# Taken-back groups behind the 512-column groups alone, another order of the x blocks, and a transpose ahead of the last state products

## The chip, the cores and the metric

The program runs on all 8 cores of one Trainium2 chip. Each core has TensorE (PE, with its weight loads as PEld), VectorE (DVE), ScalarE (ACT), GpSimd (POOL), a SyncE queue (SP) and 16 DMA engines. The metric is the device time of one execution in microseconds, which is that of the slowest core; lower is better. Nothing is exchanged between cores: each works on the positions that it owns, and recomputes what it needs of earlier ones.

## What is computed

One layer of an inference step: a projection of x (2,048 prompt positions and 8 short sample streams of 16) whose columns go to two branches, a state-space branch and an attention branch over the 256 best keys, then an output projection and a layer norm. The part that the change touches is the first branch's convolution and its chunk states:

```python
h = jnp.einsum('bld,de->ble', x, w_in)
z_s, xbc, dtr, q, k, v, z_a, qi, ki, wi = jnp.split(h, cuts, axis=-1)
...
out = conv_b + xpad[:, 0:L] * conv_w[0]
for j in range(1, CONV_W):
    out = out + xpad[:, j:j + L] * conv_w[j]
xbc = jax.nn.silu(out)
xs, bm, cm = jnp.split(xbc, [D_SSM, D_SSM + N_SSD_GROUPS * D_STATE], axis=-1)
...
chunk_states = jnp.einsum('bcjgn,bcjgrp->bcgrpn', bm, xd * to_end[..., None])
```

`xbc` has 1,536 columns: 8 blocks of 128 for x, 2 for B and 2 for C.

## The kernel before

Four stages follow one another: `stage_project`, `stage_ssd`, `stage_attend`, `stage_out`. At the end of each all engines meet at a barrier, and the next stage's transfers are issued behind it. The change lies in `stage_project`.

A core holds 2,064 positions: 1,792 earlier ones, cut into pieces of 512, 512, 512 and 256 columns (`PRE_CUTS`), and its own 256 with 16 sample positions, a piece of 272 (`OWN_CUT`). A block is 128 columns of the weight, a *group* is one block by one piece: 24 matmuls (8 slices of the 1,024 inputs, three products of high and low parts each) into one PSUM bank. `plan_projections` lists the blocks and groups in their order. The B blocks and two of the x blocks are made early, while VectorE is busy with choosing keys, and their raw projections are spilled to DRAM: the four blocks in `SPILL`, as kind "raw". Later they are *taken back* (groups with a number of `NMADE` or more, 5 a block, 20 in all): ScalarE issues the load, and TensorE computes nothing for them. The six other x blocks are made late, and the taken-back groups are put between their groups, in the order of `SPILL`: two ahead of all (`LEAD`), then one behind each made group as long as fewer than 15 are placed, then one behind every second.

Each of these groups, made or taken back, gets a convolution, and `convs` lists them in order, 52 in all: two of C, 10 of B and 40 of x. `schedule` walks through `ORDER` for each engine. For a group i that is the n-th convolution:

- TensorE computes the group (L675), if it is a made one.
- ScalarE issues a load of a taken-back group of up to two convolutions ahead, copies the bank into the buffer `raw` (L929, or L919 to L924 for the own piece) or sets the three columns ahead of it, and applies SiLU to convolution n-1 (L989).
- VectorE convolves: one multiply and three multiply-adds on `acc` (L1073, L1076).
- TensorE transposes convolution n-3 (`turn`, L735, `LAG` = 3; pieces of earlier positions only) into one of two banks. VectorE copies a B tile out (L1289) or weights an x tile into `xw`, which has two buffers (L1293).
- TensorE multiplies convolution n-5 into the chunk state, if it is an x tile (`state`, L750). A transpose waits until the bank of the tile two before it has been read, and a product waits for its weighted tile.

Behind the last group, a loop over the last five convolutions does what is left: for each, its transpose if that is left, then its state product. ScalarE then copies the two state banks (L995), and the stage ends.

The weights of a block pass through three slots. ScalarE casts the high part (`high`, L787), GpSimd subtracts it to get the low part (L1013), both in two halves. For x blocks behind the first, `schedule` puts the cast three entries of `ORDER` ahead of the block's first group (taken-back groups count as entries), or later if the slot is still in use.

Of the kernel before, what the change touches and what calls it, by code (L numbers as in the profile page):

```python
# [82 lines left out]
class Build:  # L83


    def __init__(self, nc, ins, outs):
# [4 lines left out]
        self.v_new = nc.dram_tensor("v_new", [NT, KVG * HD], F32).ap()  # L91
        self.raw_sp = nc.dram_tensor("raw_sp", [len(SPILL), P, TOK], F32).ap()
        self.zs_sp = nc.dram_tensor("zs_sp", [DS // P, P, OWNW], F32).ap()
# [38 lines left out]

SPILL = [("B", 0), ("B", 1), ("x", 7), ("x", 3)]
OWN_BY = 12
C_AFTER = (0, 2)
OWN_FIRST = 0
# [3 lines left out]
def plan_projections():  # L142
# [23 lines left out]
    all_cuts = PRE_CUTS + [OWN_CUT]  # L166
    whole = [("K", 1), "V"] + [("raw", n) for n in range(len(SPILL))]
    done, early = 0, 0
# [20 lines left out]
    order = list(range(len(groups)))  # L189
    back = [(None,) + k + cut for k in SPILL for cut in all_cuts]  # L190
    reloads = []
# [3 lines left out]
        order.append(-len(reloads))  # L195
    for n in range(LEAD):
        reload()
    CLOSE = 3 * len(all_cuts)
    for k in [("x", i) for i in range(8) if ("x", i) not in SPILL]:
        b = block(*k)  # L200
        for cut in all_cuts:
            order.append(len(groups))
            group(b, cut)
            if own:
                order.append(len(groups))
                group(block(*own.pop(0)), OWN_CUT)
            if len(reloads) < len(back) and (len(reloads) < CLOSE or order[-1] % 2):
                reload()
    assert not own and len(reloads) == len(back)
    order = [i if i >= 0 else len(groups) - 1 - i for i in order]  # L210
# [4 lines left out]
BLOCKS, GROUPS, ORDER, NMADE = plan_projections()  # L215
# [54 lines left out]
def stage_project(nc, b):  # L270

    with ExitStack() as ctx:
        sem = semaphores(nc, ctx)
        PS, ins = b.PS, b.ins
        m = b.map("x", b.xo_end)
# [40 lines left out]
        NST, NRAW, NACC, NXW, LAG = 2, 4, 4, 2, 3  # L316
# [107 lines left out]
        convs = [i for i in ORDER if GROUPS[i][1] in ("C", "B", "x")]  # L424
        back = [i for i in ORDER if i >= NMADE]
# [4 lines left out]
        pre_of = {i: n for n, i in enumerate(pres)}  # L430
# [53 lines left out]
        def schedule(x_own, x_piece, cached, half, group, keep_keys, rows, unit, first_conv, high, silu_of, turn, state):  # L484
# [5 lines left out]
            for blk in range(NBLK):  # L490
                if SLOTS[blk][1] is None:
                    high(blk)
                elif by_act(blk):
# [2 lines left out]
                        early = ORDER[max(ORDER.index(early), ORDER.index(FIRST_USE[blk]) - 3)]  # L496
                    highs.setdefault(early, []).append(blk)
            waiting = []
            x_own()
            for i in ORDER:  # L500
                for piece in X_PIECES.get((i, 0), ()):
# [28 lines left out]
                if n is not None:  # L530
# [4 lines left out]
                        turn(convs[n - LAG])  # L535
                    if n >= LAG + 2 and convs[n - LAG - 2] in pre_of:
                        state(convs[n - LAG - 2])
            silu_of(convs[-1])
            for i in convs[-LAG - 2:]:
                if i in pre_of and i in convs[-LAG:]:  # L540
                    turn(i)
                if i in pre_of:
                    state(i)

        def nothing(*_):
            pass
# [2077 lines left out]
```

## Time and profile before

| | us |
|---|---|
| median of 3 runs | 842.09 (840.32 to 843.88) |
| the profiled execution | 839.5 |
| its span on the slowest core, core 6 | 837.7 |
| spans of cores 0, 1, 2, 3 | 835.0, 828.3, 832.6, 835.3 |
| spans of cores 4, 5, 7 | 831.1, 831.5, 832.1 |

In the slowest core TensorE is busy for 91% of the span, VectorE for 74%, ScalarE for 42% and GpSimd for 25%. Busy time of TensorE is modelled at the end of a matmul, so consecutive matmuls overlap in the records, and the time of a group is read from one start to the next. "Clock" is the share of full speed that TensorE was granted. Waits are read with their releaser: the engine and line that ended the idle time. Times of the timeline are counted from the first instruction of the core.

### The profile page before, as it was taken

How to read it: one execution, taken by the hardware profiler on the slowest of the kernel's cores; microseconds unless marked ns; L12 is line 12 of the kernel's file. 1: busy time of each engine (PE TensorE's matmuls, PEld its weight loads, DVE VectorE, ACT ScalarE, POOL GpSimd, SP SyncE). 2: the span in 40 equal slices, each digit the busy share in tenths (PEclk: the TensorE clock that was granted, in tenths of full speed). 3: DMA queues.
4: the chain of work that ended last, by engine and by line, in shares of the span. 5: the costliest groups of instructions: out<-in, count | busy, mean ns of one | idle time of the engine just before them, and what ended most of it. 6: DMA issues, size and time to landing. Idle time of an engine off the chain costs nothing. (4 is left out here: it accounts for less than half of the span.)

```text
span 837.7 us, 12031 instructions; the slowest of 8 cores (828.3 to 837.7 us)
## 1 busy us (share of the span) xinstructions
PE 759.4 (91%) x4636; PEld 661.8 (79%) x4636; DVE 618.0 (74%) x1042; ACT 353.8 (42%) x632; POOL 209.4 (25%) x150
## 2 busy tenths in 40 slices
PE   3889879999998999779799999799997999999994
PEld 3757668999887888668688888698796778777993
DVE  2679896999999999987797775334464777667456
ACT  3334454366346532432332331344343854557331
POOL 3320022100673640010110110177465900004000
PEclk9989999999999999899999999699899999999997
DMA  8830013212333343120101100176246000011731
GB/s 247 234 112 14 13 39 96 69 52 76 117 126 102 102 133 122 61 64 27 57 20 52 39 10 17 35 260 211 85 136 232 26 1 14 13 53 49 274 132 54
DMA packets 37705, 74.86 MB, mean 89 GB/s; under 512 B 5136, under 2 KB 16304, under 8 KB 35856
## 3 DMA queue, kind: packets, MB, share of 16 engines
q1 hardware_dynamic: 24032, 54.06, 20.4%
q10 hardware_dynamic: 13616, 20.04, 7.3%
q8 instruction: 37, 0.61, 0.3%
q14 instruction: 20, 0.16, 0.1%
HBM read 59.54 MB, written 14.54 MB: 88 GB/s over the span
## 5 line engine op out<-in xcount | busy, mean ns | idle before, releaser
L675 PE MATMUL PS<-x_xh,w_wh 128*128 128x512 f32 (+3 forms) x416 | 157.4, 378 | 6.2 <-DVE x_xl L1046 4.3
L675 PE MATMUL PS<-x_xl,w_wh 128*128 128x512 f32 (+3 forms) x416 | 154.5, 371 | 0.0
L675 PE MATMUL PS<-x_xh,w_wl 128*128 128x512 f32 (+3 forms) x416 | 154.0, 370 | 0.0
L1013 POOL TENSOR_TENSOR w_wl<-w_raw_w_raw,w_wh 128x512 fp32r<-128x512 f32 (+1 forms) x54 | 75.5, 1405 | 206.4 <-ACT w_wh L787 203.7
L1136 DVE TENSOR_SCALAR_CACHE_REDUCE spare_spare<-index_S,all_few 128x2048 bf16<-128x2048 f32 (+1 forms) x66 | 99.3, 1542 | 0.0
L675 PEld LDWEIGHTS PS<-x_xh,w_wh 128*128 128x128 f32 (+1 forms) x416 | 79.4, 191 | 21.2 <-issue 3.5
L675 PEld LDWEIGHTS PS<-x_xl,w_wh 128*128 128x128 f32 (+1 forms) x416 | 79.1, 190 | 14.3 <-issue 0.8
L675 PEld LDWEIGHTS PS<-x_xh,w_wl 128*128 128x128 f32 (+1 forms) x416 | 79.5, 191 | 12.9 <-issue 0.3
L948 ACT ACTIVATE PS<-index_S,all_few 128x1920 f32<-128x1920 f32 (+1 forms) x33 | 61.6, 1867 | 64.7 <-DVE all_few L1145 49.5
L1076 DVE SCALAR_TENSOR_TENSOR state_acc<-raw_raw,all_par,state_acc 128x512 f32<-128x512 f32 (+2 forms) x117 | 83.0, 710 | 4.2
L675 PE MATMUL PS<-own_xo_h,w_wh 128*128 128x272 f32 (+2 forms) x200 | 61.4, 307 | 16.4 <-DVE own_xo_l L1037 12.9
L1011 POOL CAST w_wh<-w_raw_w_raw 128x512 fp32r<-128x512 f32 x34 | 28.5, 838 | 183.2 <-DMA w_raw_w_raw<-in_w_cols 183.1
L2312 DVE TENSOR_TENSOR low_slots_ptl<-PS,top_slots_pth 128x512 fp32r<-128x512 f32 x62 | 41.7, 687 | 30.7 <-ACT top_slots_pth L2238 30.5
L1813 POOL TENSOR_TENSOR w_wl<-w_raw_w_raw,w_wh 128x512 fp32r<-128x512 f32 x32 | 45.3, 1438 | 70.6 <-ACT w_wh L1705 70.5
L675 PE MATMUL PS<-own_xo_h,w_wl 128*128 128x272 f32 (+2 forms) x200 | 60.2, 301 | 0.0
L675 PE MATMUL PS<-own_xo_l,w_wh 128*128 128x272 f32 (+2 forms) x200 | 60.2, 301 | 0.0
L1122 DVE SCALAR_TENSOR_TENSOR index_S<-index_relu,all_wi,index_S 128x512 f32<-128x512 f32 (+2 forms) x70 | 48.9, 735 | 9.3 <-ACT index_relu L941 8.0
L675 PEld LDWEIGHTS PS<-own_xo_h,w_wh 128*128 128x128 f32 (+1 forms) x200 | 39.8, 199 | 18.5 <-POOL w_wl L1013 6.6
L941 ACT ACTIVATE index_relu<-PS 128x512 f32<-128x512 f32 (+2 forms) x70 | 36.6, 544 | 38.7 <-PE PS L707 19.6
L2238 ACT CAST top_slots_pth<-PS 128x512 fp32r<-128x512 f32 x62 | 35.3, 585 | 39.1 <-PE PS L2182 37.1
L1073 DVE TENSOR_SCALAR state_acc<-raw_raw,all_par 128x512 f32<-128x512 f32 (+2 forms) x39 | 20.3, 520 | 32.4 <-ACT raw_raw L929 32.3
L1531 PE MATMUL PS<-own_xo_h,w_wh 128*128 128x272 f32 x128 | 41.1, 321 | 0.5 <-POOL w_wl L1813 0.5
(367 smaller groups left out, 1893.9 us busy)
## 6 DMA issues: line engine op xcount, KB each, us to landing
w_raw_w_raw<-in_w_cols SPq DMA_DIRECT2D x50, 256.0 KB, 3.4
w_raw_w_raw<-in_w_cols SPq DMA_DIRECT2D x16, 512.0 KB, 3.8
out_raw_raw<-in_w_out SPq DMA_DIRECT2D x8, 1024.0 KB, 5.3
x_raw_x_raw<-in_x_T SPq DMA_DIRECT2D x2, 2048.0 KB, 15.1
raw_sp<-staged_st ACTq DMA_DIRECT2D x12, 256.0 KB, 2.1
raw_raw<-raw_sp ACTq DMA_DIRECT2D x8, 257.5 KB, 3.1
v_sp<-staged_st ACTq DMA_DIRECT2D x8, 256.0 KB, 2.1
k_raw_k_raw<-k_sp SPq DMA_DIRECT2D x2, 1024.0 KB, 6.7
```

What stands on the lines that cost most here:

```text
L675: last = mm(PS[0:cols, i % 4, 0:w], weight_of(blk, a)[:, kt, 0:cols], x_of_tokens(x, kt, c0, w), start=(kt == 0 and n == 0), stop=(kt == K ...
L941: ac(relu[0:SROWS[j], k % 2, 0:w], PS[0:SROWS[j], (4, 5, 7)[n % 3], 0:w], ACT.Relu).then_inc(relu_done, 1)
L948: ac(PS[:, 4:8, :].rearrange("p a c -> p (a c)")[:, 0:SEL[0][1]], codes, ACT.Sign, scale=-1.0, bias=cand[:, 0:1], accum_out=count[:, 0:1]) ...
L1011: gp.tensor_copy(high_part, raw_part).then_inc(w_hi_by_pool, 1)
L1013: gp.tensor_tensor(weight_of(blk, 1)[:, kk, :], raw_part, high_part, ALU.subtract).then_inc(w_lo, 1)
L1076: v.scalar_tensor_tensor(dst, src[:, j:j + W], wgt[j], dst, ALU.mult, ALU.add).then_inc(conv, 1)
L1122: ins_ = v.scalar_tensor_tensor(to, src, by, to, ALU.mult, ALU.add)
L1136: v.tensor_scalar(spare[0:SROWS[j], j - 1, 0:SEL[j][1]], code_view(j, n), cand[0:SROWS[j], j:j + 1], None, ALU.is_ge, ALU.add, accum_out=c ...
L1531: last = mm(to, (wh, wl)[a][:, k % NSW, kt, :], (xo_h, xo_l)[q][:, kt, PRE - XO:], start=(kt == 0 and n == 0), stop=(kt == KT - 1 and n == 2))
L1813: gp.tensor_tensor(wl[:, s, kk, :], w_raw[:, s, kk, :], wh[:, s, kk, :], ALU.subtract).then_inc(w_lo, 1)
L2238: nc.scalar.copy(pt[0][:, s].rearrange("p h c -> p (h c)"), PS[:, PT_BANK[c % 3], :]).then_inc(pt_hi, 1)
L2312: v.tensor_tensor(pt[1][:, s].rearrange("p h c -> p (h c)"), PS[:, PT_BANK[c % 3], :], pt[0][:, s].rearrange("p h c -> p (h c)"), ALU.subt ...
```

## The change

Three things are edited. The blocks in `SPILL` are now B1, B0, x6, x7, and the six other x blocks are made in the order 4, 5, 0, 1, 2, 3. A taken-back group is placed behind a made group of 512 columns only, and behind each of them, until none is left. The list of what is left behind the last group is walked otherwise: one transpose is issued, then the oldest state product, and so on; where made groups follow the last convolution, these pairs would stand behind them.

```diff
-SPILL = [("B", 0), ("B", 1), ("x", 7), ("x", 3)]
+SPILL = [("B", 1), ("B", 0), ("x", 6), ("x", 7)]
+X_MADE = [4, 5, 0, 1, 2, 3]
...
-    CLOSE = 3 * len(all_cuts)
-    for k in [("x", i) for i in range(8) if ("x", i) not in SPILL]:
+    for k in [("x", i) for i in X_MADE]:
...
-            if len(reloads) < len(back) and (len(reloads) < CLOSE or order[-1] % 2):
+            if len(reloads) < len(back) and cut[1] == 512:
                 reload()
...
+            to_turn, to_state = ([i for i in convs[-m:] if i in pre_of] for m in (LAG, LAG + 2))
+            last_own = [i for i in ORDER[ORDER.index(convs[-1]) + 1:] if i < NMADE]
...
-            silu_of(convs[-1])
-            for i in convs[-LAG - 2:]:
-                if i in pre_of and i in convs[-LAG:]:
-                    turn(i)
-                if i in pre_of:
-                    state(i)
+                if i in last_own:
+                    if i == last_own[0]:
+                        silu_of(convs[-1])
+                    if to_turn:
+                        turn(to_turn.pop(0))
+                    state(to_state.pop(0))
+            if not last_own:
+                silu_of(convs[-1])
+            while to_state:
+                if to_turn:
+                    turn(to_turn.pop(0))
+                state(to_state.pop(0))
```

Both orders have 88 made and 20 taken-back groups, and both end with the own piece of a made block. The last three 512-column groups are followed by the taken-back third, fourth and own piece of x7 in the new order; in the old one the last taken-back group stands behind the second group of the fifth made block.

VectorE, from the fourth piece of the first made x block on, before. Each pair of L1073 and L1076 is one convolution, its width the last number (275 is an own piece); x3 at a row's end means three such instructions:

```order
L1073 TENSOR_SCALAR state_acc<-raw_raw,all_par 128x256
L1076 SCALAR_TENSOR_TENSOR state_acc<-raw_raw,all_par,state_acc 128x256 x3
L1289 COPY state_b_tok<-PS 128x2x128
L1073 TENSOR_SCALAR acc_acc_last<-raw_raw,all_par 128x512
L1076 SCALAR_TENSOR_TENSOR acc_acc_last<-raw_raw,all_par,acc_acc_last 128x512 x3
L1293 TENSOR_TENSOR xw_xw<-PS,all_wgt 128x512
L1073 TENSOR_SCALAR state_acc<-raw_raw,all_par 128x275
L1076 SCALAR_TENSOR_TENSOR state_acc<-raw_raw,all_par,state_acc 128x275 x3
L1073 TENSOR_SCALAR state_acc<-raw_raw,all_par 128x512
L1076 SCALAR_TENSOR_TENSOR state_acc<-raw_raw,all_par,state_acc 128x512 x3
L1293 TENSOR_TENSOR xw_xw<-PS,all_wgt 128x256
L1073 TENSOR_SCALAR state_acc<-raw_raw,all_par 128x512
```

The same place after (L1081 and L1084 are the same lines):

```order
L1081 TENSOR_SCALAR state_acc<-raw_raw,all_par 128x256
L1084 SCALAR_TENSOR_TENSOR state_acc<-raw_raw,all_par,state_acc 128x256 x3
L1297 COPY state_b_tok<-PS 128x2x128
L1081 TENSOR_SCALAR acc_acc_last<-raw_raw,all_par 128x275
L1084 SCALAR_TENSOR_TENSOR acc_acc_last<-raw_raw,all_par,acc_acc_last 128x275 x3
L1301 TENSOR_TENSOR xw_xw<-PS,all_wgt 128x512
L1081 TENSOR_SCALAR state_acc<-raw_raw,all_par 128x512
L1084 SCALAR_TENSOR_TENSOR state_acc<-raw_raw,all_par,state_acc 128x512 x3
L1081 TENSOR_SCALAR state_acc<-raw_raw,all_par 128x512
L1084 SCALAR_TENSOR_TENSOR state_acc<-raw_raw,all_par,state_acc 128x512 x3
L1301 TENSOR_TENSOR xw_xw<-PS,all_wgt 128x256
L1081 TENSOR_SCALAR state_acc<-raw_raw,all_par 128x512
```

Between the 256-column and the 275-column convolution of the made block no 512-column one of a taken-back block stands any more, and two come together later, behind the made 512-column groups.

ScalarE at the cast of the weights of the second made x block (L787), before. L989 is a SiLU (`kept_bc` that of a B block's own piece), L842 the load of a taken-back group, L850 sets the columns ahead of one:

```order
L989 ACTIVATE kept_bc<-state_acc 128x275
L842 DMA raw_raw<-raw_sp 128x515
L850 COPY raw_raw<-all_few 128x3
L787 CAST w_wh<-w_raw_w_raw 128x512 x2
L989 ACTIVATE state_acc<-state_acc 128x256
```

And after (the lines stand 8 further down; L861 to L863 set and keep the ends of a taken-back own piece):

```order
L997 ACTIVATE acc_acc_last<-acc_acc_last 128x256
L861 COPY raw_raw<-all_par 128x3
L862 COPY all_last_53<-raw_raw 128x3
L863 COPY all_last_53<-raw_raw 128x3
L795 CAST w_wh<-w_raw_w_raw 128x512 x2
L997 ACTIVATE state_acc<-state_acc 128x512
```

The cast stood between the SiLU of B's own piece and that of the made block's 256-column piece; it now stands one made group earlier, ahead of the SiLU of the third 512-column piece.

TensorE behind the last group of the stage, before (L735 transposes, L750 state products; equal rows in a row are joined):

```order
L735 MATMUL PS<-all_ident,state_acc 128x128 x4
L750 MATMUL PS<-xw_xw,state_b_tok 128x128 x8
L735 MATMUL PS<-all_ident,state_acc 128x128 x4
L750 MATMUL PS<-xw_xw,state_b_tok 128x128 x4
L735 MATMUL PS<-all_ident,state_acc 128x128 x2
L750 MATMUL PS<-xw_xw,state_b_tok 128x128 x2
```

And after:

```order
L743 MATMUL PS<-all_ident,state_acc 128x128 x4
L758 MATMUL PS<-xw_xw,state_b_tok 128x128 x4
L743 MATMUL PS<-all_ident,state_acc 128x128 x2
L758 MATMUL PS<-xw_xw,state_b_tok 128x128 x8
```

Behind the first four transposes, 14 products and 6 transposes in three turns were left; now 12 products and 2 transposes are, in one.

## Rows read from the trace of the kernel before

**Rows 1.** Windows, TensorE of core 6: window, length, busy (matmuls), clock, DMA share, GB/s.
```profile
373.00:381.00 8.00, 7.89 (x32) 0.79 0.17 37
...
408.00:417.00 9.00, 8.40 (x35) 0.81 0.19 54
...
530.00:538.00 8.00, 5.97 (x26) 0.59 0.04 11
```

**Rows 2.** Waits, core 6, 320 to 540: total us, times, longest.
```profile
PE PS L750 <- DVE xw_xw L1293: 8.6, 5, 2.6
...
PE PS L735 <- DVE xw_xw L1293: 6.1, 5, 2.1
```

**Rows 3.** Timeline, TensorE of core 6: start, duration, instruction, [idle before, its releaser].
```profile
365.77 0.63 PE L735 MATMUL PS<-all_ident,state_acc 128*128 128x128 f32 x4 [2.14 <-DVE xw_xw L1293]
...
373.11 1.16 PE L750 MATMUL PS<-xw_xw,state_b_tok 128*128 128x128 f32 x8 [2.58 <-DVE xw_xw L1293]
...
401.26 0.63 PE L735 MATMUL PS<-all_ident,state_acc 128*128 128x128 f32 x4 [1.83 <-DVE xw_xw L1293]
...
408.60 2.08 PE L750 MATMUL PS<-xw_xw,state_b_tok 128*128 128x128 f32 x8 [2.58 <-DVE xw_xw L1293]
...
472.81 0.63 PE L735 MATMUL PS<-all_ident,state_acc 128*128 128x128 f32 x4 [1.34 <-DVE xw_xw L1293]
```

**Rows 4.** Timeline, core 6: VectorE and GpSimd at one cast.
```profile
365.98 3.33 DVE L1076 SCALAR_TENSOR_TENSOR state_acc<-raw_raw,all_par,state_acc 128x256 f32<-128x256 f32 x3
...
366.23 2.80 POOL L1013 TENSOR_TENSOR w_wl<-w_raw_w_raw,w_wh 128x512 fp32r<-128x512 f32 x2 [52.31 <-ACT w_wh L787]
```

**Rows 5.** Timeline, TensorE of core 6, around a 256-column and a 272-column group.
```profile
493.32 0.60 PE L735 MATMUL PS<-all_ident,state_acc 128*128 128x128 f32 x4
...
496.62 0.60 PE L735 MATMUL PS<-all_ident,state_acc 128*128 128x128 f32 x4
...
497.06 0.61 PE L750 MATMUL PS<-xw_xw,state_b_tok 128*128 128x128 f32 x4
...
500.53 1.05 PE L750 MATMUL PS<-xw_xw,state_b_tok 128*128 128x128 f32 x8
```

**Rows 6.** Timeline, VectorE of core 6: two convolutions and what follows them.
```profile
388.67 0.55 DVE L1073 TENSOR_SCALAR state_acc<-raw_raw,all_par 128x512 f32<-128x512 f32 x1
...
391.50 0.68 DVE L1289 COPY state_b_tok<-PS 128x512 f32<-128x512 f32 x1
...
392.10 0.41 DVE L1073 TENSOR_SCALAR state_acc<-raw_raw,all_par 128x256 f32<-128x256 f32 x1
...
392.54 1.52 DVE L1076 SCALAR_TENSOR_TENSOR state_acc<-raw_raw,all_par,state_acc 128x256 f32<-128x256 f32 x3
...
393.98 0.68 DVE L1293 TENSOR_TENSOR xw_xw<-PS,all_wgt 128x512 f32<-128x512 f32 x1
```

**Rows 7.** Timeline, core 6, behind the last group of the stage.
```profile
527.10 0.60 PE L735 MATMUL PS<-all_ident,state_acc 128*128 128x128 f32 x4
...
528.03 0.42 DVE L1073 TENSOR_SCALAR acc_acc_last<-raw_raw,all_par 128x275 f32<-128x275 f32 x1 [1.36 <-ACT raw_raw L924]
...
530.00 0.68 DVE L1293 TENSOR_TENSOR xw_xw<-PS,all_wgt 128x512 f32<-128x512 f32 x1
...
530.73 1.42 PE L750 MATMUL PS<-xw_xw,state_b_tok 128*128 128x128 f32 x8 [2.14 <-DVE xw_xw L1293]
...
538.06 1.07 ACT L995 COPY late_St<-PS 128x512 f32<-128x512 f32 x2 [7.52 <-PE PS L750]
```

**Rows 8.** Timeline, core 2: a first wait, and behind the last group.
```profile
365.68 0.63 PE L735 MATMUL PS<-all_ident,state_acc 128*128 128x128 f32 x4 [2.14 <-DVE xw_xw L1293]
...
529.01 1.16 PE L750 MATMUL PS<-xw_xw,state_b_tok 128*128 128x128 f32 x8 [2.14 <-DVE xw_xw L1293]
...
534.03 1.07 ACT L995 COPY late_St<-PS 128x512 f32<-128x512 f32 x2 [5.21 <-PE PS L750]
```

**Rows 9.** Transfers issued from 495 to 560: count, size of each, median us to landing.
```profile
w_raw_w_raw<-in_w_cols SPq DMA_DIRECT2D x5, 512.0 KB, 5.0
```

## The prediction

> **What bounds the kernel now.** The change touches one stretch of the first stage, so I read the windows first, then the waits, then the timeline of that stretch. The windows say that TensorE is nearly full but not quite, and that its granted clock falls in a few places [rows 1]. The waits of the stretch name one partner: TensorE waits for VectorE's weighted x tiles (L1293), five times before products (8.6 us) and five times before transposes (6.1 us) [rows 2]. All else that waits there (ScalarE, VectorE for ScalarE's copies) waits because TensorE is busy. So TensorE is the bound, and each wait of it is time.
>
> The waits aren't even. There are seven from 365.77 to 472.81: 2.14 and 2.58 us in the first x block, 1.83 and 2.58 in the second, 1.34 as the last [rows 3], and two under 0.6. Three more of together 3.4, the first of 2.14, stand at the end [rows 7]; that leaves 11.3 of the 14.7 us for the seven. The large ones lie where groups of 256 and 272 columns are computed: those are short on TensorE (2.9 and 3.0 us: from row 493.32 plus 0.44 to 496.62, from 497.06 plus 0.44 to 500.53 [rows 5]; a 512-column group takes 5.5), while a taken-back group behind each costs VectorE as much as any. After the long ones the clock is at its lower level for a while: 0.79 and 0.81 of full on average [rows 1].
>
> Who needs whom: call each convolution of the list a step. TensorE transposes step n-3 and multiplies step n-5 behind step n, and VectorE weights step n-3 behind its convolution of step n. So TensorE gets past step n only when VectorE has done step n-2.
>
> **The order of the groups.** VectorE's prices: 2.83 us for a 512-column convolution (388.67 to 391.50), 0.60 for the copy or weighting of a transposed 512 tile (391.50 to 392.10), 1.88 for 256 columns (392.10 to 393.98) [rows 6], 1.97 for 275 (528.03 to 530.00 [rows 7]). The evacuation between the end of a group and VectorE's start takes 0.93 (527.10 to 528.03 [rows 7]); I take 1.1 for 512 columns, whose copy is longer. Before, around the two narrow groups of the first x block, VectorE has 256, 512, 275, 512 columns to convolve, 9.5 us, with tiles and a stretch of 1.8 us more (below) some 13 us; TensorE has 5.9 us of groups and 1.3 to 3 us of small products. Hence 4.7 us of waits. After, no taken-back group stands there: 256 and 275 columns, 3.9 us, so the two groups cover it. The 18 taken-back groups behind the two leading ones now stand behind exactly the 18 groups of 512 columns that aren't taken back, one each.
>
> Such a pair costs VectorE 2 x 2.83 + 2 x 0.60 = 6.9 us. TensorE has 5.5 us for the group, plus up to 2 x (0.44 + 0.89) = 2.7 for two transposed and two multiplied tiles (0.44 for four transposes is 496.62 to 497.06 [rows 5]; 0.89 for four fp32 products, each two passes, is twice that); in x stretches about 8. Balanced, with little over.
>
> One thing moves with the order: ScalarE's cast of the next x block's weights stands three entries before that block's first use. It stood between the narrow groups; it now stands behind the third 512-column pair. It releases GpSimd's two subtractions (2.8 us), and while they run, VectorE's three 256-column operations took 3.33 us [rows 4] instead of 1.52 [rows 6]: 1.8 us, five times in the stretch. Walked through the new order from the end of the first 256-column group (at 363.2 in core 6: 365.77 less 2.14 of idle less 0.4 [rows 3]), these 1.8 us are what makes TensorE wait: VectorE is done with the third group's tile 1.1 + 2.8 + 1.8 + 0.6 = 6.3 us after the group ends, TensorE has by then 1.3 to 2.7 + 2.9. The walk gives waits of 1.7, 1.9 (in three pieces), 1.6, 1.8 and 1.4 us for the five blocks, 8.4 us; none in the last x block, which has no cast behind it. With 0.13 us of handover for eight waits: 9.4 us.
>
> GpSimd's hold on VectorE is weighed once. The row shows 1.8 us lost under 2.8 us of subtractions. The Trainium skill, page "SBUF — State Buffer", section "Who interferes with whom", calls the shared port pair an exclusive lock that a VectorE instruction with two SBUF inputs contends for; if both subtractions held VectorE for their whole length, it would lose 2.8, and the sum below would be 5 us worse. The 512-column operations that are now under the subtractions are such instructions, as the 256-column ones were; the row decides, and I keep 1.8.
>
> **The end of the stage.** Let T0 be the end of the last group (527.10). Before, 14 products and 10 transposes are left behind it, in a chain that goes to VectorE three times: 528.03 the last convolution, 530.00 the weighting, 530.73 the products, then transpose, weighting, products, transpose, weighting, products, and ScalarE copies the sums at 538.06 [rows 7], T0 + 10.96. In core 2, whose clock stayed up, the same chain ends at 534.03, and the wait before is the same [rows 8]; that is 5.02 from its 529.01, where core 6 needs 7.33 from 530.73. So the clock's fall is 2.3 of core 6's 10.96.
>
> After, the third part of the last made block is transposed behind the last group, since a taken-back group in between counts as a step and moves the made ones up. Left are: four transposes and four products (1.33), the short piece's two transposes (0.22), two products (0.44), to T0 + 2.0; VectorE's last convolution ends at T0 + 2.9 (as 530.00 does now), the weighting behind it releases four products at T0 + 3.63 (as 530.73), and these and the last two end at T0 + 4.96. The written-out part of the edit (a transpose ahead of the products of another step) is worth 0.8 of this, the length of one trip to VectorE (transpose 0.2, weighting 0.5, less overlap); the order gives the rest. The branch for groups behind the last convolution is never taken, as the last group is a convolution. Gain: 3.6 us where the clock stays up, 6.0 where it fell before, or 1.3 less if it falls in the 1.6 us of idle at T0 + 2.
>
> What must not be late instead: weights of 512 KB for the next stage are asked for at T0 + 0.2 and take 5.0 us to land [rows 9], T0 + 5.2; ScalarE's copies end at T0 + 6.1. The cover is 0.9 us; a landing of 3 us more would cost 2. The taken-back groups are asked for two steps ahead, which is over 5 us of VectorE's work against transfers of the same size class; nothing there gets nearer.
>
> **The sum.** TensorE's work from 363.2 on is the same in both: 15 x 5.48 + 5 x 2.87 + 6 x 3.03 = 114.8 us of groups, 25 x 0.44 + 10 x 0.22 = 13.2 of transposes, 23 x 0.89 + 8 x 0.44 = 24.0 of products: 152.0. After: 152.0 + 9.4 + 1.8 (waits at the end) = 163.2. Before: core 6 took 174.8 (to 538.0), core 2 took 171.0 (from 365.68 less 2.55 to 534.0 [rows 3, 8]). So core 6 gains 11.6 and a core without its extra falls of the clock gains 7.8. Core 6 was the slowest at 837.7; cores 0 and 3, at 835.0 and 835.3, gain about 8 and would then be the slowest near 827. That is 10.5 below, if no core loses its clock anew; I take 10, as one of eight usually does. The profiled execution took 839.5 us, 2.6 less than the median of the runs shown, 842.09; the difference is between executions, so the gain is taken off the median: **832**.
>
> The stages behind start at a barrier and load what they need from there, so they shift as a whole.
>
> **The rivals.**
> *The waits only move.* VectorE's work is the same and is now more evenly late: if GpSimd costs 2.8 instead of 1.8 and the pairs in the B stretches (where TensorE has no products for the second member and only 6.8 us in a pair) wait 1 us each, the middle gains nothing and the end alone 3.6 to 6: 836 to 838.5. For it speaks that 8.4 of my 19 us of old loss stay already; against it that the second half, where pairs and single groups alternate, has but one wait of 1.34 us today. 15 in 100.
> *The clock falls at each block.* Today it fell after 2.6 us of idle, and not after 1.8 [rows 1, 3]; mine are at most 1.7, but one per block. One fall costs 1.7 us (8 us at 0.79, or 9 at 0.81). Five would leave 1.5 of the 10: 840.5. The Trainium skill, page "TensorE: Matmul & The Clock Gate", section "HAM oscillation — how this bites in real kernels", describes just that: idle that returns with each tile lowers the clock each time. The second block's fall [rows 3] agrees, the later short waits don't. 7 in 100.
> *Slower: VectorE becomes the bound of every pair.* 1.1 + 6.9 = 8.0 against 6.8 for TensorE is 1.15 us in 18 pairs, 21 us, and five times 1.8 on top: 30 us of waits where I count 9.4. That is 10 us slower than before: 852. It turns at 19 us of loss, 1.06 us a pair. Against it: VectorE runs on while TensorE multiplies, and in x stretches TensorE needs 8. 6 in 100.
> *Nothing reaches the end*, because the next stage starts on a transfer (cover 0.9 us) or loses its clock instead: 839 to 842. 5 in 100.
>
> **How the numbers follow.** My forecast (7 to 15 us less) has 67 in 100. The range of 827 to 838.5 takes in it and the first rival; the other three and the forecast's far end are left out, some 20 in 100. A measurement of this kernel can tell about 0.5% (4.2 us) from no change: faster is the forecast and most of the first rival, 0.79; within 0.5% is the rest of it, the clock and the transfer, 0.15; slower is 0.06.
>
> **What would show it.** Right: waits of TensorE for L1293 in the stretch fall from 14.7 to about 10 us, none over 1.8, and they stand behind the 256-column groups; VectorE's stretched operations are 512 columns wide; the last copy of sums starts 5 us behind the last group; no window at 0.8 of the clock in the middle. Wrong: waits in every pair, a clock under 1.0 in the middle, more than 7 us behind the last group, or a later start of the next stage's first weights.

## The result, and the profile after

| | before | after |
|---|---|---|
| spans of cores 0 to 3, us | 835.0, 828.3, 832.6, 835.3 | 824.8, 825.6, 825.7, 819.9 |
| spans of cores 4 to 7, us | 831.1, 831.5, 837.7, 832.1 | 826.6, 819.6, 822.8, 826.9 |
| the profiled execution, us | 839.5 | 828.72 |
| ratio to before, first series | 1 | 0.9856 (0.9816 to 0.9897) |
| ratio to before, second series (`e9_after_again`) | 1 | 0.9884 (0.9857 to 0.9910) |

The ratios compare executions in which no die ran at a lower clock than the other, two of the five of the changed kernel in the first series (828.72 and 829.33 us; the other three took 843.7 to 897.5) and three of seven in the second.

The change makes the kernel faster, as neither interval reaches 1: by 12.1 us by the first series (842.09 x 0.0144), by 9.8 us by the second, narrower one; the slowest core's span is 10.8 us shorter. I had forecast 10.

For all that follows I measure a *stretch* in each core of a kernel's profiled execution: from the end of a wait of some 5 us that all kernels share (343.18 in the rows below; three cores, two of `e7_narrow_too` and one of `e6_small_cast`, lack it and are left out) to ScalarE's copies of the state sums, which end the stage's work. Its mean over the cores is 192.3 us before (191.2 in four cores, 195.8 in core 6) and 184.6 after. What lies behind the copies takes 298.6 us before and 298.4 after: nothing is given back. TensorE of core 7, the slowest, start, duration, instruction, idle before and its releaser (`L743` is the old L735, `L758` the old L750, `L1301` the old L1293); this answers to [rows 3]:

```profile
343.18 1.11 PE L743 MATMUL PS<-all_ident,state_acc 128*128 128x128 f32 x4 [4.97 <-ACT state_acc L997]
...
365.80 0.41 PE L743 MATMUL PS<-all_ident,acc_acc_last 128*128 128x128 f32 x2 [1.78 <-ACT state_acc L997]
...
390.07 0.63 PE L743 MATMUL PS<-all_ident,state_acc 128*128 128x128 f32 x4 [0.32 <-DVE xw_xw L1301]
...
395.75 0.63 PE L743 MATMUL PS<-all_ident,acc_acc_last 128*128 128x128 f32 x4 [1.28 <-ACT state_acc L997]
...
429.10 1.16 PE L758 MATMUL PS<-xw_xw,state_b_tok 128*128 128x128 f32 x8 [1.43 <-DVE xw_xw L1301]
...
456.48 0.63 PE L743 MATMUL PS<-all_ident,acc_acc_last 128*128 128x128 f32 x4 [1.78 <-ACT state_acc L997]
...
491.61 0.63 PE L743 MATMUL PS<-all_ident,state_acc 128*128 128x128 f32 x4 [1.27 <-ACT state_acc L997]
```

The six waits behind the first row sum to 7.9 us, where there were seven of 11.3; the largest is 1.78 where there were two of 2.58. In the first block two stood, 4.7 us together; one of 1.78 stands there now. The 11.3 are those of cores 3 and 6: in the six other cores the seven sum to 9.7, since the second one is 1.04 there and not 2.58 (`e3_old_rule` below shows why). The wait of the end is the next fence's.

The waits view of the same stretch, which answers to [rows 2]:

```profile
PE PS L743 <- ACT state_acc L997: 11.1, 5, 5.0
PE PS L758 <- DVE xw_xw L1301: 2.9, 2, 1.5
...
PE PS L743 <- DVE xw_xw L1301: 0.3, 1, 0.3
```

Of the first row 5.0 us are the shared wait; the other 6.1 in four, and the 2.9 with one of the end in it, are the middle's and the end's. Most of what is left goes by another name than before: ScalarE's SiLU, not VectorE's weighted tile.

The windows, TensorE, of core 2 before and of core 6 after (length, busy, granted clock, DMA share, GB/s), in answer to [rows 1]:

```profile
345.00:395.00 50.00, 46.52 (x263) 0.95 0.15 43
395.00:425.00 30.00, 25.57 (x150) 0.94 0.16 45
```

```profile
345.00:395.00 50.00, 46.59 (x284) 1.00 0.10 30
395.00:425.00 30.00, 30.00 (x187) 1.00 0.12 36
```

Before, seven of eight cores have a clock of 0.94 in the second window; after, all eight have 1.00 there. In the first it is 0.94 to 0.97 before and 0.97 to 1.00 after, and what is missing after lies behind the shared wait.

One cast, core 7, VectorE and GpSimd, in answer to [rows 4]:

```profile
390.85 4.15 DVE L1084 SCALAR_TENSOR_TENSOR state_acc<-raw_raw,all_par,state_acc 128x512 f32<-128x512 f32 x3
...
391.35 3.10 POOL L1021 TENSOR_TENSOR w_wl<-w_raw_w_raw,w_wh 128x512 fp32r<-128x512 f32 x2 [26.84 <-ACT w_wh L795]
```

The end of the stage, core 7, in answer to [rows 7], and the transfers issued from 490 to 560, in answer to [rows 9]:

```profile
522.58 0.60 PE L743 MATMUL PS<-all_ident,state_acc 128*128 128x128 f32 x4
...
522.77 0.33 SPq L629 DMA_DIRECT2D w_raw_w_raw<-in_w_cols  x1
...
523.51 0.42 DVE L1081 TENSOR_SCALAR acc_acc_last<-raw_raw,all_par 128x275 f32<-128x275 f32 x1 [0.47 <-ACT raw_raw L932]
...
523.97 1.58 DVE L1084 SCALAR_TENSOR_TENSOR acc_acc_last<-raw_raw,all_par,acc_acc_last 128x275 f32<-128x275 f32 x3
...
525.48 1.01 DVE L1301 TENSOR_TENSOR xw_xw<-PS,all_wgt 128x512 f32<-128x512 f32 x2
...
526.21 1.60 PE L758 MATMUL PS<-xw_xw,state_b_tok 128*128 128x128 f32 x12 [1.48 <-DVE xw_xw L1301]
527.86 1.07 ACT L1003 COPY late_St<-PS 128x512 f32<-128x512 f32 x2 [1.83 <-PE PS L758]
```

```profile
w_raw_w_raw<-in_w_cols SPq DMA_DIRECT2D x7, 512.0 KB, 4.4
```

T0 is 522.58. VectorE's last convolution ends at 525.48, T0 + 2.90; its weightings release the last products at T0 + 3.63; ScalarE copies at T0 + 5.28, in all eight cores within 0.01, where it was 8.65 in four cores and 10.3 to 11.0 in the four whose clock fell.

### The profile page after: what moved, and what is told of

It is laid out like the page before. It is cut to its first block and busy times, and to the rows that moved or that the text cites. A ratio compares the mean times of both kernels' runs of the same rounds, so it can differ in the third digit from the quotient of the medians.

```text
span 826.9 us, 12031 instructions; the slowest of 8 cores (819.6 to 826.9 us)
## 1 busy us (share of the span) xinstructions
PE 751.3 (91%) x4636; PEld 653.9 (79%) x4636; DVE 617.5 (75%) x1042; ACT 353.1 (43%) x632; POOL 211.5 (26%) x150
## 5 line engine op out<-in xcount | busy, mean ns | idle before, releaser
L1021 POOL TENSOR_TENSOR w_wl<-w_raw_w_raw,w_wh 128x512 fp32r<-128x512 f32 (+1 forms) x54 | 77.2, 1434 | 193.6 <-ACT w_wh L795 190.9
L1084 DVE SCALAR_TENSOR_TENSOR state_acc<-raw_raw,all_par,state_acc 128x512 f32<-128x512 f32 (+2 forms) x117 | 87.0, 743 | 4.2
L683 PEld LDWEIGHTS PS<-own_xo_h,w_wh 128*128 128x128 f32 (+1 forms) x200 | 39.8, 199 | 18.0 <-issue 12.1
L997 ACT ACTIVATE state_acc<-state_acc 128x512 f32<-128x512 f32 (+1 forms) x34 | 19.9, 585 | 59.0 <-DVE state_acc L1084 59.0
L1081 DVE TENSOR_SCALAR state_acc<-raw_raw,all_par 128x512 f32<-128x512 f32 (+2 forms) x39 | 19.3, 496 | 30.3 <-ACT raw_raw L937 30.3
```

Source lines behind the costliest of these rows:

```text
L683: last = mm(PS[0:cols, i % 4, 0:w], weight_of(blk, a)[:, kt, 0:cols], x_of_tokens(x, kt, c0, w), start=(kt == 0 and n == 0), stop=(kt == K ...
L1021: gp.tensor_tensor(weight_of(blk, 1)[:, kk, :], raw_part, high_part, ALU.subtract).then_inc(w_lo, 1)
L1084: v.scalar_tensor_tensor(dst, src[:, j:j + W], wgt[j], dst, ALU.mult, ALU.add).then_inc(conv, 1)
```

## The experiments

The theory: TensorE waits where VectorE is late at the narrow groups. The changed order takes away two 512-column convolutions from there, and what is left comes from the one thing that still falls on that place, GpSimd's subtraction behind ScalarE's cast, which stretches VectorE's convolution. The rivals: what is left is VectorE's sum, pair by pair, wherever things stand; or ScalarE's queue, which the waits view names. At the end, the order and the new loop each have a share.

| kernel | waits in the middle | T0 to copies | stretch, mean |
|---|---|---|---|
| before | 11.3 | 8.65 (10.3 to 11.0 in four cores) | 192.3 |
| `e2_end_only` | 11.3 | 6.40 | 188.5 |
| `e7_narrow_too` | 11.4 (13.0 in cores 0, 1) | 6.41 | 190.6 (cores 2, 3) |
| `e3_old_rule` | 11.3 | 6.40 | 189.0 |
| `e1_old_end` | 7.9 | 6.27 (6.47 and 6.63 in two cores) | 185.7 |
| after | 7.9 | 5.28 | 184.6 (again: 184.3) |
| `e6_small_cast` | 8.0 | 5.28 | 184.8 |
| `e8_cast_last` | 7.7 | 5.28 | 184.8 |
| `e4_cast_later`, `e10_cast_two` | 2.0 | 5.28 | 178.6 |
| `e5_no_read` | 0.3 | 5.28 | 176.5 |

The waits are summed over one core of each kernel. The 192.3 of before have the clock's falls at the end in them; in the four cores without these it is 191.2. A sum near 11.3 is of a core whose clock stayed up between the two waits of the first block; where it fell there, `before` and `e3_old_rule` have 9.7. In `e7_narrow_too` only cores 2 and 3 have a clock of 1.00 from 425 to 505, as all cores of the other kernels have, so its numbers are theirs; in cores 0 and 1, with 0.98 there, the stretch is 191.6 and 193.9.

**The new loop behind the old order.** In the kernel before, only the loop behind the last group is the new one; the planner's edit is undone:

```diff
-SPILL = [("B", 1), ("B", 0), ("x", 6), ("x", 7)]
-X_MADE = [4, 5, 0, 1, 2, 3]
+SPILL = [("B", 0), ("B", 1), ("x", 7), ("x", 3)]
...
-            if len(reloads) < len(back) and cut[1] == 512:
+            if len(reloads) < len(back) and (len(reloads) < CLOSE or order[-1] % 2):
```

> The kernel before with the new loop over what is left at the end, and nothing else. Theory: the middle is as before, 11.3 us of waits. At the end the transposes of the third piece are issued ahead of the first piece's products and those of the fourth ahead of the second's, so that one trip to VectorE is hidden: from the end of the last group to ScalarE's copies 6.5 to 8 us, where a core with its clock up took 8.6. 1 to 2 us faster than before. Rival (the end's gain of 3.4 us comes from this loop and not from the order): 5.3 us, as in the changed kernel.

Measured: ratio 0.9942 (0.9919 to 0.9965), T0 to copies 6.40, and the seven waits of the middle unchanged to 0.04 us (its core 0 against core 6 of before). So the loop alone is worth 2.25 us at the end (8.65 less 6.40), and some 2 us more in the four cores where the clock fell there before: the one wait of 1.79 that is left does not bring it down. In the stretch the loop alone is worth 3.8 us (192.3 less 188.5); some of that is the clock in the middle, which was at 0.94 from 395 to 425 in two cores here and in seven before, though nothing in the middle was changed.

**The old loop behind the new order.**

```diff
-            while to_state:
-                if to_turn:
-                    turn(to_turn.pop(0))
-                state(to_state.pop(0))
+            for i in convs[-LAG - 2:]:
+                if i in pre_of and i in convs[-LAG:]:
+                    turn(i)
+                if i in pre_of:
+                    state(i)
```

> The changed kernel with the old loop over what is left at the end: the last short transpose stands behind the products of the piece before it. Theory: from the end of the last group to ScalarE's copies 6.1 us instead of 5.3, 0.8 more, and the middle is the same to 0.1 us in each wait. Rival (the loop brings the end's gain): over 8 us.

TensorE of core 3 at the end:

```profile
527.60 1.16 PE L752 MATMUL PS<-xw_xw,state_b_tok 128*128 128x128 f32 x8 [1.70 <-DVE xw_xw L1295]
...
529.49 0.91 PE L752 MATMUL PS<-xw_xw,state_b_tok 128*128 128x128 f32 x4 [0.52 <-DVE xw_xw L1295]
```

6.27 instead of 5.28 in six of the cores: two trips to VectorE (1.70 and 0.52 us) where the new loop has one of 1.48. Behind the new order the loop is worth 1.0. In cores 0 and 3 it is 6.63 and 6.47, as the clock fell behind these waits (in core 0, 0.50 from 528 to 532). The order alone brings 2.38 (8.65 to 6.27), the loop alone 2.25, both 3.37: the two edits save in part the same trip, and their shares depend on which one is counted first.

**The old rule of placing, with the new block order and the new loop.**

```diff
-            if len(reloads) < len(back) and cut[1] == 512:
+            if len(reloads) < len(back) and (len(reloads) < CLOSE or order[-1] % 2):
```

> The changed kernel (new block order, new end) with the old rule for where a taken-back group stands: behind each made group up to the fifteenth, then behind every second. Theory (the rule is what moves the middle, the block order is neutral): the waits of before come back in the middle, about 11 us with two of 2.6, and the end of the stage is longer again, since no taken-back group stands between the last made ones: from the end of the last group to ScalarE's copies 8 us or more instead of 5.3. 9 to 12 us slower than the changed kernel. Rival (the block order brings the gain): no slower than the changed kernel by more than 3 us.

TensorE of core 1, and under it the same second wait in core 0 (371.71):

```profile
366.99 0.63 PE L744 MATMUL PS<-all_ident,state_acc 128*128 128x128 f32 x4 [2.15 <-DVE xw_xw L1302]
...
374.34 1.16 PE L759 MATMUL PS<-xw_xw,state_b_tok 128*128 128x128 f32 x8 [2.59 <-DVE xw_xw L1302]
...
400.86 0.63 PE L744 MATMUL PS<-all_ident,state_acc 128*128 128x128 f32 x4 [1.81 <-DVE xw_xw L1302]
...
408.21 1.16 PE L759 MATMUL PS<-xw_xw,state_b_tok 128*128 128x128 f32 x8 [2.59 <-DVE xw_xw L1302]
...
528.85 0.41 PE L744 MATMUL PS<-all_ident,state_acc 128*128 128x128 f32 x2 [1.79 <-DVE xw_xw L1302]
```

```profile
371.71 1.16 PE L759 MATMUL PS<-xw_xw,state_b_tok 128*128 128x128 f32 x8 [1.05 <-DVE xw_xw L1302]
```

The windows from 366 to 370 of core 0 and from 368 to 372 of core 1, columns as above:

```profile
366.00:370.00 4.00, 4.00 (x22) 0.60 0.00 0
```

```profile
368.00:372.00 4.00, 3.75 (x31) 1.00 0.08 31
```

In core 1 the large waits are all back (2.15, 2.59, 1.81, 2.59: those of before to 0.02 us), and the end is at 6.40. The stretch is 4.4 us longer than the changed kernel's, not 9 to 12: the end keeps most of its gain by the new loop, and the falls of the clock, which come back too (0.94 from 395 to 425 in six cores), cost less than I thought. The windows show why. In core 0 the clock falls between the two waits of the block, and the second wait is then 1.05 us instead of 2.59: TensorE is slower, VectorE is not, and what the fall costs the wait gives back. Only a fall behind the last such wait of a block is paid for in full; in the kernel before that was so in core 6, behind both of its waits of 2.58 [rows 1, 3], and in six of the other cores in the second block.

The kernel differs from `e2_end_only` in the order of the blocks alone, 189.0 against 188.5: the new block order is worth nothing by itself. It is the rule of placing that brings 4.4 us, 1.1 of it at the end. The rule moves the cast with the groups, as it counts entries: how much of the old waits was the cast, and how much the taken-back groups, no run here tells apart.

**A taken-back group behind the narrow groups too**, until none is left: the opposite of the change's rule.

```diff
-            if len(reloads) < len(back) and cut[1] == 512:
+            if len(reloads) < len(back):
```

> The changed kernel, where a taken-back group is placed behind every made group, the narrow ones too, until none is left: the doubled dose of what the change took away (20 taken-back groups behind the first 18 made ones), so all are spent after the first four made x blocks. Theory (a taken-back group behind a 256-column or an own group costs some 2.3 us of waiting each, four places and more in the first blocks, while the last two blocks have no taken-back group and no waits but the cast's): waits of 15 to 20 us in the middle, none in the last third; behind the last group a shorter list than before but a longer one than in the changed kernel, T0 to the copies 6.3 to 8.7 us; stretch 192 to 197, near that of the kernel before (192.3) or longer. Rival (where the groups are placed does not matter, VectorE's sum is the same): stretch 184 to 187.

Measured: stretch 190.6, 11.4 us of waits in eight places, T0 to copies 6.41. The rival (184 to 187) falls: where the groups stand matters. My 15 to 20 us were too many. The waits are of the old kind and size (in core 3 2.15, 1.84, 2.58, 2.15, each at a block's narrow groups), 1.7 us more in all than in cores of before with the same clock (11.4 against 9.7, 13.0 against 11.3), but no block has more than two of them; I had counted on more.

**GpSimd writes but doesn't read.** For the x blocks behind the first, the subtraction is replaced by a fill of the same tiles:

```diff
+                        if BLOCKS[blk][0] == "x" and blk > LATE:
+                            gp.memset(weight_of(blk, 1)[:, kk, :].bitcast(F32), 0.0).then_inc(w_lo, 1)
+                            continue
```

> The changed kernel, where GpSimd's subtraction for the x blocks behind the first is a fill with zeros of the same 128x512 tiles: it reads nothing, and the low part of these weights is left out of the result. Theory (the waits in the middle come from VectorE's convolution being stretched by GpSimd's subtraction, 4.14 us for three operations instead of 2.33): VectorE's operations at the cast come back to 2.33, the waits of the middle, 7.9 us in core 7, fall under 2, and the stretch from the first wait to ScalarE's last copies is 178 to 179 us, where the changed kernel has 184.6. Rival (ScalarE's cast, which delays the copies and SiLUs behind it by 1.1 us, makes the waits): they stay over 6, and the stretch is 183 to 185. Rival (five 512-column convolutions stretched or not, TensorE waits since VectorE is slower in every pair): the same.

Core 5, the place that in the changed kernel is at 390.85:

```profile
386.05 1.14 ACT L795 CAST w_wh<-w_raw_w_raw 128x512 fp32r<-128x512 f32 x2
...
386.24 2.33 DVE L1087 SCALAR_TENSOR_TENSOR state_acc<-raw_raw,all_par,state_acc 128x512 f32<-128x512 f32 x3
...
386.72 1.05 POOL L1022 MEMSET w_wl<- 128x512 f32 x2 [27.00 <-ACT w_wh L795]
```

VectorE's three operations are back to 2.33 us, with ScalarE's cast as long as ever; of the waits of the middle one of 0.33 is left, and the stretch is 176.5, 8.0 us shorter, and shorter than my 178 to 179. Both rivals fall.

**ScalarE's cast cut short.** Two of each 128 columns are cast for the same blocks:

```diff
-                        cp(weight_of(blk, 0)[:, kk, :], weight_of(blk, 2)[:, kk, :]).then_inc(w_hi, 1)
+                        few = slice(0, 2 if BLOCKS[blk][0] == "x" and blk > LATE else NR if BLOCKS[blk][0] == "kdw" else P)
+                        cp(weight_of(blk, 0)[:, kk, few], weight_of(blk, 2)[:, kk, few]).then_inc(w_hi, 1)
```

> The changed kernel, where ScalarE's cast of the same x blocks covers 2 of each 128 columns (about 0.2 us for both instructions instead of 1.14); the high part of the other columns is left out of the result. GpSimd's subtraction is as before. Theory (VectorE stretched by GpSimd): the subtraction starts at most 0.5 us earlier, VectorE's three operations still take about 4.1 us, and 6.5 to 8 us of waits stay in the middle; stretch 183.5 to 185. Rival (the queue of ScalarE behind its cast): the waits that the profile puts down to ScalarE's SiLU, 6.1 us in five, go, and the stretch is 179 to 180.

Core 6:

```profile
357.10 0.41 PE L743 MATMUL PS<-all_ident,acc_acc_last 128*128 128x128 f32 x2 [1.78 <-ACT state_acc L998]
...
381.94 0.30 ACT L796 CAST w_wh<-w_raw_w_raw 128x8 fp32r<-128x8 f32 x2
382.14 4.15 DVE L1085 SCALAR_TENSOR_TENSOR state_acc<-raw_raw,all_par,state_acc 128x512 f32<-128x512 f32 x3
382.22 3.52 POOL L1022 TENSOR_TENSOR w_wl<-w_raw_w_raw,w_wh 128x512 fp32r<-128x512 f32 x2 [26.42 <-ACT w_wh L796]
```

The cast is down from 1.14 to 0.30 us, yet VectorE's operations take 4.15, and the wait of 1.78 that the profile puts down to ScalarE's SiLU is where it was; 8.0 us in all. So ScalarE is not the cause, though its line is named. The rows of the changed kernel show why it is named:

```profile
360.18 0.43 ACT L997 ACTIVATE acc_acc_last<-acc_acc_last 128x256 f32<-128x256 f32 x1
...
364.98 0.68 DVE L1297 COPY state_b_tok<-PS 128x512 f32<-128x512 f32 x1
365.09 0.63 ACT L997 ACTIVATE state_acc<-state_acc 128x512 f32<-128x512 f32 x1 [3.17 <-DVE state_acc L1084]
```

The wait at 365.80 ends 0.14 us behind VectorE's copy of the bank (364.98 + 0.68 = 365.66) and 0.08 behind ScalarE's SiLU (365.09 + 0.63 = 365.72). But the tile that TensorE transposes there is the 256-column one, whose SiLU ran at 360.18; what it needed was the bank. Both ends follow VectorE's stretched convolution, and the later of the two got the name.

**The cast two entries ahead instead of three.**

```diff
-                        early = ORDER[max(ORDER.index(early), ORDER.index(FIRST_USE[blk]) - 3)]
+                        early = ORDER[max(ORDER.index(early), ORDER.index(FIRST_USE[blk]) - 2)]
```

> The changed kernel with the cast of the next x block's weights two entries ahead of its first use instead of three, so that it stands behind the 256-column group, where VectorE has 256 and 275 columns to convolve and TensorE 5.9 us of groups. Theory (GpSimd's subtractions lengthen VectorE's two-input operations by 1.8 us where VectorE has no slack, and TensorE waits for it): the six waits of TensorE between the first x block and the last group, 7.8 us, fall under 2 us, and the kernel is 6 to 7 us faster than the changed one, some 823 us. Rival 1 (ScalarE's cast itself holds its SiLU back, and the SiLU is what TensorE's transposes wait for, as the profile names it): the cast holds ScalarE for 1.15 us wherever it stands, so that the waits shrink to no less than 4 us in all. Rival 2 (the cast comes too late for the low part of the weights): TensorE waits 1 us or more for GpSimd at the first group of each x block, 5 us in all, and nothing is gained.

> The changed kernel with ScalarE's cast two entries ahead of a late x block's first group, once more beside it: 5.9 us less in the stretch than the changed kernel. Theory: 4 to 6 us faster than the run above, lowest time 822 to 825, waits of the middle 2.0 us, all under 0.6. Rival (the 824.57 was a good chip, the stretch's gain is given back in a later stage): within 2 us of the run above.

> The changed kernel once more, beside the version of the next run and the kernel before, to narrow the interval of its ratio (0.9816 to 0.9897 so far). From the stretches of all cores (192.3 us before, 184.6 after, nothing given back behind it) the typical core gains 7.7 and the slowest 10.8: ratio 0.987 to 0.991, lowest time 828 to 830. If the earlier 0.9856 was right: 0.984 to 0.987.

Core 0 of `e4_cast_later`, TensorE's two largest waits of the middle, then VectorE, then GpSimd:

```profile
393.91 0.63 PE L743 MATMUL PS<-all_ident,state_acc 128*128 128x128 f32 x4 [0.46 <-ACT state_acc L997]
...
422.90 1.16 PE L758 MATMUL PS<-xw_xw,state_b_tok 128*128 128x128 f32 x8 [0.52 <-DVE xw_xw L1301]
...
389.81 3.35 DVE L1084 SCALAR_TENSOR_TENSOR state_acc<-raw_raw,all_par,state_acc 128x512 f32<-128x512 f32 x3
393.09 0.68 DVE L1301 TENSOR_TENSOR xw_xw<-PS,all_wgt 128x512 f32<-128x512 f32 x1
393.69 0.76 DVE L1081 TENSOR_SCALAR state_acc<-raw_raw,all_par 128x256 f32<-128x256 f32 x1
...
391.33 2.98 POOL L1021 TENSOR_TENSOR w_wl<-w_raw_w_raw,w_wh 128x512 fp32r<-128x512 f32 x2 [26.33 <-ACT w_wh L795]
```

I had forecast 6 to 7 us less than the changed kernel and waits under 2. It is the fastest of all kernels that compute the reference: ratio 0.9820 (0.9795 to 0.9846) in the first series and 0.9817 (0.9792 to 0.9843) beside the changed kernel's 0.9884 in the second, 5.6 us between them there. The stretch is 5.9 us shorter and the waits are 2.0 us; both rivals of that forecast fall. What lies behind the copies takes 299.2 and 299.3 us on average, against the changed kernel's 298.4 and 298.6; the cores of one kernel differ by some 3 us there, so whether 0.8 is given back stays open. The subtraction still stretches VectorE, but less (3.35 for three operations instead of 4.15, and 0.76 instead of 0.41 for the next one), and a step later. My reading, which no run tests by itself: TensorE computes the own piece and then a 512-column group, and VectorE has only a 256- and a 275-column convolution to do meanwhile.

**The cast one entry ahead.**

```diff
+                        early = ORDER[max(ORDER.index(early), ORDER.index(FIRST_USE[blk]) - 1)]
```

> The changed kernel with ScalarE's cast of a late x block one entry ahead of the block's first group instead of three (the version with two took 178.6 us for the stretch). Theory: the cast stands behind the copies of the own piece, some 0.4 us before TensorE wants the high part; with 0.6 us to the first half and 1.5 for GpSimd's first subtraction TensorE waits 1 to 2 us for weights in front of each of the five blocks, 5 to 10 in all, and VectorE's trouble is gone as with two. Stretch 183 to 188. Rival (small products stand in between and cover the weights): 177.5 to 179.

TensorE of core 6:

```profile
392.01 0.47 PE L683 MATMUL PS<-x_xh,w_wh 128*128 128x512 f32 x1 [1.42 <-POOL w_wl L1021]
```

And its waits from 345 to 525:

```profile
PE PS L683 <- POOL w_wl L1021: 7.4, 5, 1.7
```

As the theory said: the waits for VectorE are gone but for one of 0.34, and five waits for the weights' low part stand in their place, 7.4 us in all. Of the three places tried, two entries ahead is the best.

Not tried is the new rule with the old block order: there the tiles of two x blocks of one head group would add in turns to sums in one PSUM bank, which the new order avoids; no run shows what that would do.

## Why the prediction was right, and where it was off

**The waits of the middle.** Walked: 1.7, 1.9 in pieces, 1.6, 1.8 and 1.4 us, 8.4 in all, none in the last block. Measured: 1.78, 1.60 in two pieces, 1.43, 1.78 and 1.27, 7.9 in all, none in the last block. The 1.0 us of handover that I put on top of the walk isn't there. The cause that the walk gave, VectorE stretched by 1.8 us in front of the narrow groups, is the one that `e5_no_read` and `e4_cast_later` show.

**GpSimd's hold on VectorE.** I took the row's 1.8 us against the 2.8 that the exclusive lock of the Trainium skill, page "SBUF — State Buffer", section "Who interferes with whom", would cost if it held VectorE for both subtractions' whole length. Measured: 4.15 less 2.33, 1.82 us, under 3.10 us of subtractions, and the same 4.15 under 3.52 in `e6_small_cast`. The size was right, but the choice between row and lock was a false one. Core 6 of `e6_small_cast`, the same operations as above one by one:

```profile
382.14 0.75 DVE L1085 SCALAR_TENSOR_TENSOR state_acc<-raw_raw,all_par,state_acc 128x512 f32<-128x512 f32 x1
382.22 1.82 POOL L1022 TENSOR_TENSOR w_wl<-w_raw_w_raw,w_wh 128x512 fp32r<-128x512 f32 x1 [26.42 <-ACT w_wh L796]
382.92 1.66 DVE L1085 SCALAR_TENSOR_TENSOR state_acc<-raw_raw,all_par,state_acc 128x512 f32<-128x512 f32 x1
384.00 1.74 POOL L1022 TENSOR_TENSOR w_wl<-w_raw_w_raw,w_wh 128x512 fp32r<-128x512 f32 x1
384.62 1.67 DVE L1085 SCALAR_TENSOR_TENSOR state_acc<-raw_raw,all_par,state_acc 128x512 f32<-128x512 f32 x1
```

The two take turns. VectorE's first operation, which was there first, keeps its 0.75 us; the second and the third each end 0.55 us behind the end of a subtraction (384.58 behind 384.04, 386.29 behind 385.74) and lose 0.91 us each, which are the 1.82. The trace agrees with the lock of that section, taken instruction by instruction. It agrees in kind as well: by the same section such an instruction contends with one that reads SBUF and not with one that only writes it, and the fill in `e5_no_read` cost VectorE nothing (0.75 us for each of its three operations).

**The mark that failed.** I wrote that the waits for L1293 would fall to about 10 us. Under that name (now L1301) there are 3.2; four of the middle's six waits are put down to ScalarE. The waits were right and their name was wrong: I took for granted that the new waits would be told as the old ones were, though a transpose waits for a bank as well as for a SiLU.

**The end.** T0 + 2.90 and T0 + 3.63 came out as said. The copies came at 5.28, not 4.96: the term that was short is the last six products, 1.33 us in my sum and 1.65 (526.21 to 527.86) on the chip. The share of the loop, 0.8, measures 1.0 behind the new order; as "the order gives the rest" it stands only if the loop is counted last, since it is worth 2.25 alone. The sum puts the wait of the end at 1.8 where its own walk has 1.6; it was 1.48.

**The clock.** It fell nowhere behind a wait of the middle, as forecast, though up to 1.78 us of idle stayed in each block, and 1.48 at the end didn't bring it down either. What I hadn't seen is that it fell before in nearly all cores, core 2 too, and that a fall between two waits is paid back by the second one; it did no harm to the sum, as core 2's 171.0 us had the falls in them. The reason that I gave doesn't hold, though: in core 6 it fell after 2.6 us of idle and not after 1.8, but six other cores of the same kernel fell behind the wait of 2.14, core 1 of `e3_old_rule` behind neither of its waits of 2.59 (1.00 from 374 to 380 and from 408.5 to 416), and two cores of `e1_old_end` behind waits of 1.70 and 0.52. So that it stayed up in all eight cores was in part luck.

**The sum.** From the first narrow group to the copies I had 163.2; core 0 took 163.84 (362.24 to 526.08). That is 11.0 less than core 6 took before (11.6 forecast) and 7.1 less than core 2 (7.8 forecast). It is closer than its terms: the waits are 9.4 in core 0 (7.9 and 1.48) where I had 11.2, and the work is 154.5 where I had 152.0. A 512-column group takes 5.57 us from its first row to the next work behind it, and not 5.48, as in core 0:

```profile
368.54 0.48 PE L683 MATMUL PS<-x_xh,w_wh 128*128 128x512 f32 x1
...
374.11 0.38 PE L743 MATMUL PS<-all_ident,state_acc 128*128 128x128 f32 x2
```

The narrow groups take 2.95 and 3.10, not 2.87 and 3.03; with the 0.3 at the end that makes the 2.5. The two errors nearly cancel, which is luck. Nor is the whole gain waits: of core 2's 7.1 us 3.8 are (13.2 before, 9.4 after), and the other 3.3 are its two falls of the clock, of which the short second wait had paid back 1.5 before. The weights of the next stage were asked for at T0 + 0.19 and landed in 4.4 us by the median, ahead of the copies' end; the stages behind shifted as a whole. The rivals: no clock fall for each block, no wait in every pair (in the B stretches one of 0.32 that isn't the cast's, as `e5_no_read` keeps it), nothing given back behind the barrier.

## What to carry to other kernels

Work that another engine has to follow up should stand behind long instructions of the bound engine, not behind short ones: the sum is the same, but the waits are not. When such an order is mended, look at what else falls on the short places; here a cast, moved by one entry, was worth 5.6 us beside the change's own 9.8. And before the partner that a profile names is sped up, ask what else ended in the same 0.1 us.

## What was not expected of the hardware

VectorE's loss to GpSimd isn't a share of the subtractions' time but goes by instructions: 0.91 us for each of two operations that were kept waiting, and nothing for the one that had started first. So it comes to 1.8 us for 512 columns (4.15 less 2.33) and for 256 (3.33 less 1.52) alike. GpSimd loses too: two subtractions take 2.55 us where VectorE reads little of SBUF (the next stage's at 528.51 in core 0 of `e4_cast_later`) and 3.52 in `e6_small_cast`. Not all of VectorE's work is hit: the weighting, which reads PSUM and one SBUF tile, kept its 0.68 us at 393.09 under the subtraction, while the next multiply, with a single SBUF input, took 0.76 instead of 0.41. And a spell at the lower clock costs nothing as far as the next wait for VectorE would have lasted anyway (1.05 us instead of 2.59 in core 0 of `e3_old_rule`).
